# Four raw buffers for the receptance panels, mixes inside the second solution, and another order in attention

## The chip, the cores and the metric

The program runs on eight cores of one Trainium2 chip. Each core has five engines with a queue of instructions each: TensorE (PE, with its weight loads as PEld), VectorE (DVE), ScalarE (ACT), GpSimd (POOL) and SyncE (SP), which only issues transfers here. Transfers run on the core's 16 DMA engines. The metric is the device time of one launch in microseconds, that of the slowest core.

## The reference

One inference step of two layers, in f32: RWKV-7 time mixing, then attention over a sliding window with a sink, each followed by a squared-ReLU MLP. A prompt of 1024 tokens and 8 samples of one token go through it. Cut to the parts that the change touches:

```python
# layer 0, time mixing: the inputs of the scan
prev = jnp.concatenate([shift_prev[:, None, :], h[:, :-1]], axis=1)
xr, xw, xk, xv, xa, xg = [h + (prev - h) * mix[i] for i in range(6)]
r, k, v = xr @ w_r, xk @ w_k, xv @ w_v          # receptance, key, value
...
bonus = jnp.sum(r_h * k_h * r_k, axis=-1, keepdims=True) * v_h
out = ((y + bonus).reshape(B, S, D) * g) @ w_o  # y from the scan over the tokens
# layer 1, attention (16 heads, 4 key heads, window 128)
scores = einsum(q, k) * HEAD_DIM ** -0.5
scores = where(mask, scores, -inf)
m = maximum(max(scores), sink)
p = exp(scores - m)
p = p / (sum(p) + exp(sink - m))
o = einsum(p, v)
```

The scan over the tokens is done by chunks of 64 tokens. For it each chunk and head has a system with a unit triangular matrix, which is solved ahead of the scan.

## The kernel before

Every core takes keys and values of the whole prompt through the first layer, so that it can run the scan to its own 128 tokens; from receptance on it carries only the last 256 tokens and the 8 samples (264 columns, `near`), from the scan on its own tokens and two of the samples. The program has an input side (`stage_front`, `stage_loras`, `stage_kvr`), a barrier of all engines, and then the scan with the tail (`stage_tail`): the panels of both output projections, both MLPs and attention's key, value and query. In each stage there is one function per engine, and the order in which it is written is the order in which that engine works; engines meet by semaphores only.

**`stage_kvr`** goes over 24 weight panels `p` of 128 x 1024 f32 (512 KB): 0 to 7 make the keys, 8 to 15 (`V0` on) the values, 16 to 23 (`R0` on) receptance, all in `DB` = 8 blocks of 128 columns. For each panel:
- SyncE loads it into `raw[:, p % 2]` (`weights`, L1087 to L1089), one of two buffers, which the trace calls `kvr_raw`. `need_low` makes it wait until the low part of the panel two earlier has been made. The queue also carries the stores `store_v` and `store_tok` (values, and values by token), `store_r` and `store_bv` (receptance and bonus), and `first_chunks`, which loads the first chunks of the scan (`first_AR`, `first_BK`).
- ScalarE copies it rounded to fp32r, `high(p)` into `wH` (L1433). The rest, `wL`, is made by GpSimd up to panel 17 (L1248) and by VectorE from panel 18 on (L1707).
- TensorE multiplies: three products per block (high by high, high by low, low by high). A receptance panel is 24 matmuls (`receptance`).
- VectorE's `scaled(q)` takes the result of receptance block `q` from PSUM; `sums` on TensorE and `bonus` on VectorE follow.

The inputs of the panels are mixed by `Blend`: ScalarE's `keep` scales one source, VectorE's `mix` (L769, L770) adds the other, from `blend.hx`, a buffer with two places; `high` (ScalarE) and `low` (VectorE, L780) split the mix in two. Each mix adds 2 to `s_xm`; after the last of 16 it stands at 32, which is `4 * DB`.

The systems of the chunks are solved in two halves `g`. GpSimd loads the half (`systems_in`); VectorE eliminates in 30 steps (`forward(g)`, L1644 and L1646) and sets the diagonal with a memset; GpSimd sends the rows to memory (`rows_out`, L1231) and loads them back in another order (`columns_in`, L1238: one transfer for half 0, four for half 1), both into `ZX`, which the trace calls `solved`; VectorE turns the corners (`turn_corners(g)`, L1657). Then TensorE's `left(j)` and `right(j)` and ScalarE's copies `left_out` and `right_out` make the rest of the inverse, in steps `corners(m)` that stand between the receptance panels (`CORNERS`).

**Attention** stands in `stage_tail` behind the last query panel ("q", 7). TensorE: `queries` (for the rotation), `scores(0)`, `sample_scores`, `scores(1)`, then the transposes `turn(r)` (L2645), the products `values(r)` and those of the sample. `r` are two groups of eight heads, whose scores lie in the PSUM banks `acc` and `aux`. VectorE: `masked(r)` adds the mask and finds the maximum (L2959, L2962), `normal(r)` divides by the sum (L2966, L2969; for group 1 the same is written out, L3035 to L3038). ScalarE: `exps(r)` (L2757), `turned_out(r)`, and two copies that put the cached keys, transposed by TensorE at the head of `sample_scores`, into `KT`.

## Time and profile before

| what | before |
|---|---|
| times of three runs | 1155.94, 1162.58, 1162.71 us |
| median | 1162.58 us |
| the profiled execution | 1165.56 us, its span 1163.8 us (core 3, the slowest) |
| spans of the other cores | 1134.8 to 1160.1 us |
| granted TensorE clock of core 3, mean | 0.891 |
| busy, of the span | PE 966.5 us (83%), DVE 625.9 us (54%), ACT 472.5 us (41%), POOL 118.2 us (10%) |
| moved by DMA | 247.49 MB, mean 213 GB/s |
| of it the two queues that bring instructions | 79 packets with 1.29 MB, 24 packets with 0.20 MB |

All times inside the profile are microseconds from the first instruction of core 3's span. `stage_kvr` ends on core 3 at 474.7; attention's first exponentials start at 979.0, and the panels of the second output projection follow at 1005.9. Lines such as L1433 are those of the kernel before. The share of busy time is a mean over stages that have different limits, so what bounds the stretch around the change is read from that stretch.

### The profile page before, as it was taken

Reading aid. Unit: us, or ns where it says so; the run is one execution under the profiler, and the core shown is the slowest. Engines: PE = TensorE matmul, PEld = TensorE weight load, DVE = VectorE, ACT = ScalarE, POOL = GpSimd, SP = SyncE. Lnnn points to the kernel's source line nnn. Section 1 sums busy time; section 2 is a strip of 40 time slices with the busy share of each in tenths; the row PEclk is TensorE's granted clock in tenths of the full one; section 3 lists DMA queues with packets and bytes.
Section 4 is the critical chain, followed back from the end, with each engine's and each line's share of the span. In section 5 each row is a group of like instructions: output and inputs, shape, how many; then the busy total and the mean of one; then the engine's idle time right before and its main releaser. Section 6 shows DMA issues by size and latency. Waiting matters only on the chain.

```text
span 1163.8 us, 23355 instructions; the slowest of 8 cores (1134.8 to 1163.8 us)
## 1 busy us (share of the span) xinstructions
PE 966.5 (83%) x9796; PEld 867.2 (75%) x9796; DVE 625.9 (54%) x1113; ACT 472.5 (41%) x825; POOL 118.2 (10%) x110
## 2 busy tenths in 40 slices
PE   5478899987979677677668679999999885889996
PEld 3276589987979667555467677898988884689996
DVE  2654839779389924235245777555555635221223
ACT  5246957667322424323133345443534433320001
POOL 0351203112212210000002310000000000000000
PEclk9777999998999887889889878999999987878998
DMA  9951778997865794599977386758586422168874
GB/s 295 246 183 53 259 234 228 254 262 202 214 213 186 185 265 139 134 292 303 252 160 207 116 291 236 277 211 301 206 325 241 159 97 84 66 194 277 266 264 131
DMA packets 180309, 247.49 MB, mean 213 GB/s; under 512 B 76752, under 2 KB 142980, under 8 KB 173422
## 3 DMA queue, kind: packets, MB, share of 16 engines
q1 hardware_dynamic: 165948, 197.13, 55.5%
q10 hardware_dynamic: 10146, 27.84, 7.8%
q0 software_dynamic: 4112, 21.04, 5.6%
q8 instruction: 79, 1.29, 0.5%
q14 instruction: 24, 0.20, 0.1%
HBM read 199.80 MB, written 46.43 MB: 212 GB/s over the span
## 4 chain that ended last, share of the span: by engine, by line
PE 42%; DVE 6%; DMA 4%; ACT 2%; SPq 2%; issue 1%; POOL 0%; DVEq 0%; ACTq 0%
PE t_acc L2583 13%; PE t_acc L2565 7%; PE t_acc L2567 6%; PE t_acc L2566 6%; DMA c_AG<-scr_At 3%; PE c_pG L2000 2%; PE c_pU L2000 1%; PE t_aux L326 1%; SPq L1924 1%; PE c_pD L2000 1%; PE c_pA L2000 1%; DMA c_panels<-in_ada_w 1%; ACT t_S L2757 1%; ACT c_W L2156 1%; DVE t_wL L2452 1%
## 5 line engine op out<-in xcount | busy, mean ns | idle before, releaser
L1395 PE MATMUL kvr_acc<-hxH,kvr_wH 128*128 128x344 f32 x312 | 103.2, 331 | 4.5 <-ACT kvr_work L1442 3.2
L2445 ACT ACTIVATE t_wH<-c_panels 128x1024 fp32r<-128x1024 f32 x76 | 79.8, 1050 | 52.9 <-PE t_acc L2567 52.9
L1396 PE MATMUL kvr_acc<-hxL,kvr_wH 128*128 128x344 f32 x312 | 99.9, 320 | 0.0
L1397 PE MATMUL kvr_acc<-hxH,kvr_wL 128*128 128x344 f32 x312 | 99.9, 320 | 0.0
L2565 PE MATMUL t_acc<-t_AL,t_wH 128*128 128x258 f32 x320 | 93.5, 292 | 6.0 <-DVE t_AL L2843 5.0
L2452 DVE TENSOR_TENSOR t_wL<-c_panels,t_wH 128x1024 fp32r<-128x1024 f32 x76 | 93.3, 1229 | 0.9 <-ACT t_wH L2445 0.9
L2567 PE MATMUL t_acc<-t_AH,t_wL 128*128 128x258 f32 x320 | 92.2, 288 | 0.0
L2566 PE MATMUL t_acc<-t_AH,t_wH 128*128 128x258 f32 x320 | 91.9, 287 | 0.0
L2565 PE MATMUL t_acc<-t_HL,t_wH 128*128 128x258 f32 x288 | 85.8, 298 | 6.5 <-DVE t_HL L2927 6.5
L2566 PE MATMUL t_acc<-t_HH,t_wH 128*128 128x258 f32 x288 | 84.7, 294 | 0.0
L2583 PE MATMUL t_acc<-t_H,c_panels 128*128 128x130 f32 x640 | 82.3, 297 | 2.8 <-DVE t_H L2918 2.8
L2567 PE MATMUL t_acc<-t_HH,t_wL 128*128 128x258 f32 x288 | 84.6, 294 | 0.0
L2583 PEld LDWEIGHTS t_acc<-t_H,c_panels 128*128 128x128 f32 x640 | 81.7, 213 | 3.1 <-issue 3.0
L2862 DVE TENSOR_TENSOR t_smp<-t_acc,mod 128x2 f32<-128x2 f32 x80 | 12.7, 158 | 117.1 <-PE t_acc L2583 62.4
L2750 ACT ACTIVATE t_pos<-t_acc 128x258 f32<-128x258 f32 (+1 forms) x64 | 21.3, 333 | 131.2 <-PE t_acc L2583 101.8
L2565 PEld LDWEIGHTS t_acc<-t_AL,t_wH 128*128 128x128 f32 x320 | 62.3, 195 | 13.5 <-issue 6.8
L2565 PEld LDWEIGHTS t_acc<-t_HL,t_wH 128*128 128x128 f32 x288 | 58.8, 204 | 9.9 <-issue 8.6
L1395 PEld LDWEIGHTS kvr_acc<-hxH,kvr_wH 128*128 128x128 f32 x312 | 58.8, 188 | 6.6 <-issue 5.3
L2566 PEld LDWEIGHTS t_acc<-t_AH,t_wH 128*128 128x128 f32 x320 | 62.3, 195 | 0.0
L2567 PEld LDWEIGHTS t_acc<-t_AH,t_wL 128*128 128x128 f32 x320 | 62.2, 194 | 0.0
L2583 PE MATMUL t_acc<-t_G,c_panels 128*128 128x130 f32 x512 | 60.2, 281 | 0.0
L2583 PEld LDWEIGHTS t_acc<-t_G,c_panels 128*128 128x128 f32 x512 | 59.9, 197 | 0.0
(440 smaller groups left out, 2258.2 us busy)
## 6 DMA issues: line engine op xcount, KB each, us to landing
c_panels<-in_tail_panels SPq DMA_DIRECT2D x78, 1024.0 KB, 6.1
t_ada_ring<-in_ada_w SPq DMA_DIRECT2D x24, 1024.0 KB, 7.9
c_panels<-in_ada_w ACTq DMA_DIRECT2D x16, 1024.0 KB, 9.8
ada_ring<-in_ada_w SPq DMA_DIRECT2D x8, 1024.0 KB, 15.2
scr_BK<-kvr_work SPq DMA_DIRECT2D x32, 256.0 KB, 5.8
hx_saved<-hx SPq DMA_DIRECT2D x8, 516.5 KB, 3.7
kvrb_hx<-hx_saved ACTq DMA_DIRECT2D x8, 516.5 KB, 6.3
scr_A<-lora_oa POOLq DMA_DIRECT2D x8, 516.0 KB, 4.0
```

The costliest lines, as they stand in the source:

```text
L1395: pe.matmul(out, wH[:, s, b, :], net.HH[:, b, t], start=(b == 0), stop=False)
L1396: pe.matmul(out, wH[:, s, b, :], net.HL[:, b, t], start=False, stop=False)
L1397: ins = pe.matmul(out, wL[:, s, b, :], net.HH[:, b, t], start=False, stop=(b == DB - 1))
L2000: return pe.matmul(out, lhsT, rhs, start=start, stop=stop, skip_group_check=True, tile_position=(64 * k, 64 * m))
L2445: act.activation(wH[:, t], ring[:, r, u % 2], ACT.Copy).then_inc(s_whi, 1)
L2452: dve.tensor_tensor(wL[:, t], ring[:, r, u % 2], wH[:, t].bitcast(F32), ALU.subtract).then_inc(s_wlo, 1)
L2565: pe.matmul(out, wH[:, t, k, :], xL[:, k, :], start=(k == 0), stop=False)
L2566: pe.matmul(out, wH[:, t, k, :], xH[:, k, :], start=False, stop=False)
L2567: ins = pe.matmul(out, wL[:, t, k, :], xH[:, k, :], start=False, stop=(k == DB - 1))
L2583: ins = pe.matmul(out, ring[:, pair % RING, u % 2, k, :], x[:, k, c], start=(k == 0), stop=(k == DB - 1))
L2750: act.activation(pos[:, n % 3, 0:w], acc[u % 4][:, 0:w], ACT.Relu).then_inc(s_pos, 1)
L2862: dve.tensor_tensor(smp[:, n % 2, :], acc[u % 4][:, w - NS:w], gate[:, m, 1:1 + NS], ALU.mult).then_inc(s_smp, 1)
```

## The change

Three things are changed.

1. Receptance panels 18, 19, 22 and 23 get two raw buffers of their own (`more`), in the place of `blend.hx`, which is no longer read once the last two mixes are done. SyncE issues 18, 19 and 20 at place 16 of its loop and then 21, 22 and 23 at places 17, 18 and 19, four ahead of their use, where each panel was issued two ahead. 18 and 19 wait for the last mix (`s_xm` at 32), the later ones for the low part of the panel four earlier.
2. On VectorE the mixes 6 and 7 for receptance move from behind the second solution into its steps 20 and 21; the low parts 0 to 2 move into step 25, 3 to 5 into step 28, and 6 and 7 stay behind it.
3. In attention the transposes of the cached keys move to ("q", 3) and their copies to ("q", 4); TensorE makes the sample's scores ahead of group 0's; VectorE's order becomes the sample's mask, both masks, then the divisions; ScalarE's `exps(1)` goes ahead of `turned_out(0)`.

```diff
@@ -1043,7 +1043,7 @@
 
-        s_raw = [sem("raw0"), sem("raw1")]
+        s_raw, s_more = [sem("raw0"), sem("raw1")], [sem("more0"), sem("more1")]
         s_high, s_low, s_lowR, s_done, s_free, s_freeR, s_used = sem("high"), sem("low"), sem("lowR"), sem("done"), sem("free"), sem("freeR"), sem("used")
@@ -1062,6 +1062,17 @@
 
+        more = blend.hx[:].rearrange("p s t -> p (s t)")[:, 0:2 * DB * 128].rearrange("p (s k m) -> p s k m", s=2, k=DB)
+        in_more = lambda p: p >= R0 + 2 and (p - R0) % 4 >= 2
+
+        def raw_of(p):
+            return (more if in_more(p) else raw)[:, p % 2]
+
+        def loaded_raw(p):
+            if in_more(p):
+                return s_more[p % 2], 16 * ((p - R0 - 2) // 4 + 1)
+            return s_raw[p % 2], 16 * (p // 2 if p < R0 + 2 else R0 // 2 + 1)
+
         def done_before(p):
@@ -1085,8 +1096,11 @@
             def weights(p):
-                need_low(sp, p - 2)
-                sp.dma_start(raw[:, p % 2], panel(p)).then_inc(s_raw[p % 2], 16)
+                if R0 + 2 <= p < R0 + 4:
+                    sp.wait_ge(blend.s_xm, 4 * DB)
+                else:
+                    need_low(sp, p - 2 if p < R0 + 2 else p - 4)
+                sp.dma_start(raw_of(p), panel(p)).then_inc(loaded_raw(p)[0], 16)
 
@@ -1174,8 +1188,13 @@
             for p in range(NP):
-                if 0 < p < NP - 2:
+                if 0 < p < R0:
                     weights(p + 2)
+                if p == R0:
+                    weights(p + 2)
+                    weights(p + 3)
+                if R0 <= p < NP - 4:
+                    weights(p + 4)
                 if 2 <= p < DB:
@@ -1428,9 +1447,9 @@
             def high(p):
-                act.wait_ge(s_raw[p % 2], 16 * (p // 2))
+                act.wait_ge(*loaded_raw(p))
                 act.wait_ge(s_done, done_before(p - 1))
-                act.activation(wH[:, p % 2], raw[:, p % 2], ACT.Copy).then_inc(s_high, 1)
+                act.activation(wH[:, p % 2], raw_of(p), ACT.Copy).then_inc(s_high, 1)
 
@@ -1631,7 +1650,7 @@
 
-            def forward(g, aside):
+            def forward(g, aside, lows={}):
 
@@ -1646,6 +1665,8 @@
                         blend.mix(dve, DB + b)
+                    for b in lows.get(s, ()):
+                        blend.low(dve, DB + b)
                 dve.wait_ge(s_z, 60 * g + 60)
@@ -1691,10 +1712,8 @@
             forward(0, {(0, 8): [2], (0, 9): [3]})
-            forward(1, {(1, 3): [4], (1, 4): [5]})
+            forward(1, {(1, 3): [4], (1, 4): [5], (1, 20): [6], (1, 21): [7]}, {25: (0, 1, 2), 28: (3, 4, 5)})
             for b in range(6, DB):
-                blend.mix(dve, DB + b)
-            for b in range(DB):
                 blend.low(dve, DB + b)
@@ -1704,7 +1723,7 @@
                     dve.wait_ge(s_high, p - 1)
-                    dve.tensor_tensor(wL[:, p % 2], raw[:, p % 2], wH[:, p % 2].bitcast(F32), ALU.subtract).then_inc(s_lowR, 1)
+                    dve.tensor_tensor(wL[:, p % 2], raw_of(p), wH[:, p % 2].bitcast(F32), ALU.subtract).then_inc(s_lowR, 1)
                 if q == 2:
@@ -2623,12 +2642,14 @@
 
-            def sample_scores():
+            def cached_keys():
                 pe.wait_ge(s_cache, 32)
...
                 ins.then_inc(s_kt, 1)
+
+            def sample_scores():
                 pe.wait_ge(s_ktev, 2)
@@ -2690,10 +2711,12 @@
                     keys_and_values()
+                if (kind, m) == ("q", 3):
+                    cached_keys()
                 if (kind, m) == ("q", DB - 1):
                     queries()
+                    sample_scores()
                     scores(0)
-                    sample_scores()
                     scores(1)
@@ -2806,16 +2829,17 @@
                     act.activation(vrow[:], aux[3][0:NS, 0:256], ACT.Copy).then_inc(s_vev, 1)
-                if (kind, m) == ("q", DB - 1):
+                if (kind, m) == ("q", 4):
                     act.wait_ge(s_kt, 1)
...
                     act.activation(KT[:, :, WIN:WIN + 1], K[:, :, NEAR:NEAR + 1], ACT.Copy).then_inc(s_ktev, 1)
+                if (kind, m) == ("q", DB - 1):
                     exps(0)
...
                     act.activation(R[:], R[:], ACT.Exp, bias=nm1[:], accum_out=den1[:]).then_inc(s_e1, 1)
+                    exps(1)
                     turned_out(0)
-                    exps(1)
                     act.wait_ge(s_t1, 1)
@@ -3026,11 +3050,11 @@
                     rotate_queries()
+                    sample_masked()
                     masked(0)
-                    sample_masked()
+                    masked(1)
                     normal(0)
                     sample_normal()
-                    masked(1)
                     dve.wait_ge(s_e, 2)
...
                     dve.wait_ge(s_dr, 3)
```

SyncE's queue from the store of value block 6 on. `kvr_raw` and `kvrb_hx` are the places of panels (`kvrb_hx` is `blend.hx`), `scr_V` and `scr_Vc` the stores of values, `scr_Rt` and `scr_BV` those of receptance and bonus. Before:

```order
L1135 DMA scr_V<-kvr_work 128x8x128
L1136 DMA scr_V<-kvr_work 8x128
L1089 DMA kvr_raw<-in_rw_wr 128x8x128
L1130 DMA scr_Vc<-kvr_work 128x264
L1135 DMA scr_V<-kvr_work 128x8x128
L1136 DMA scr_V<-kvr_work 8x128
L1141 DMA kvr_work<-scr_Vc 128x6x264
L1089 DMA kvr_raw<-in_rw_wr 128x8x128
L1135 DMA scr_V<-kvr_work 128x8x128
L1136 DMA scr_V<-kvr_work 8x128
L1148 DMA scr_Rt<-kvr_work 128x264
L1152 DMA scr_BV<-kvr_work 128x264
```

The same place after:

```order
L1149 DMA scr_V<-kvr_work 128x8x128
L1150 DMA scr_V<-kvr_work 8x128
L1103 DMA kvrb_hx<-in_rw_wr 128x8x128 x2
L1103 DMA kvr_raw<-in_rw_wr 128x8x128
L1144 DMA scr_Vc<-kvr_work 128x264
L1149 DMA scr_V<-kvr_work 128x8x128
L1150 DMA scr_V<-kvr_work 8x128
L1155 DMA kvr_work<-scr_Vc 128x6x264
L1103 DMA kvr_raw<-in_rw_wr 128x8x128
L1149 DMA scr_V<-kvr_work 128x8x128
L1150 DMA scr_V<-kvr_work 8x128
L1162 DMA scr_Rt<-kvr_work 128x264
```

Three panels (18, 19, 20) stand where one (18) stood, and the next is 21 where it was 19. Further down the queue before has panels 20 and 21 each behind a bonus, and the first chunks ahead of panel 22:

```order
L1152 DMA scr_BV<-kvr_work 128x264
L1089 DMA kvr_raw<-in_rw_wr 128x8x128
L1148 DMA scr_Rt<-kvr_work 128x264
L1152 DMA scr_BV<-kvr_work 128x264
L1162 DMA first_AR<-scr_At 128x8x128
L1163 DMA first_BK<-scr_BK 128x8x256
L1089 DMA kvr_raw<-in_rw_wr 128x8x128
```

After:

```order
L1166 DMA scr_BV<-kvr_work 128x264
L1103 DMA kvrb_hx<-in_rw_wr 128x8x128
L1162 DMA scr_Rt<-kvr_work 128x264
L1166 DMA scr_BV<-kvr_work 128x264
L1176 DMA first_AR<-scr_At 128x8x128
L1177 DMA first_BK<-scr_BK 128x8x256
```

The panels there are 22 and 23, and none stands behind the first chunks any more.

VectorE at the end of the second solution, before (`L769` and `L770` are a mix, `L780` a low part):

```order
L1644 TENSOR_TENSOR kvr_work<-solved 128x60
L1646 TENSOR_TENSOR solved<-solved,kvr_work 128x2x30
L1650 MEMSET solved 128x64
L769 SCALAR_TENSOR_TENSOR kvr_work<-kvrb_hx,param,kvr_work 128x256
L770 SCALAR_TENSOR_TENSOR kvr_work<-sprev,param,kvr_work 128x8
L769 SCALAR_TENSOR_TENSOR kvr_work<-kvrb_hx,param,kvr_work 128x256
L770 SCALAR_TENSOR_TENSOR kvr_work<-sprev,param,kvr_work 128x8
L780 TENSOR_TENSOR hxL<-kvr_xm,hxH 128x264 x3
L780 TENSOR_TENSOR hxL<-kvr_work,hxH 128x264 x5
L1657 STREAM_TRANSPOSE kvr_work<-solved 32x2048 x2
```

After:

```order
L1665 TENSOR_TENSOR solved<-solved,kvr_work 128x2x28x3
L780 TENSOR_TENSOR hxL<-kvr_work,hxH 128x264 x3
L1663 TENSOR_TENSOR kvr_work<-solved 128x116
L1665 TENSOR_TENSOR solved<-solved,kvr_work 128x2x29x2
L1663 TENSOR_TENSOR kvr_work<-solved 128x60
L1665 TENSOR_TENSOR solved<-solved,kvr_work 128x2x30
L1671 MEMSET solved 128x64
L780 TENSOR_TENSOR hxL<-kvr_work,hxH 128x264 x2
L1678 STREAM_TRANSPOSE kvr_work<-solved 32x2048 x2
```

Two low parts are left between the solution's memset and `turn_corners(0)`, which is the last row.

VectorE in attention, before (`t_acc` and `t_aux` are the banks of the groups and of the sample's scores, `t_R` the sample's rows, `t_den` the sums):

```order
L2959 SCALAR_TENSOR_TENSOR t_S<-t_acc,t_mask 128x2x256 x4
L2962 TENSOR_REDUCE t_nm<-t_S 128x8
L2978 TENSOR_SCALAR t_R<-t_aux 32x129 x4
L2981 TENSOR_REDUCE t_nm<-t_R 128x1
L2966 RECIPROCAL t_den<-t_den 128x8
L2969 TENSOR_TENSOR t_S<-t_S,t_den 128x8x256
L2985 RECIPROCAL t_den<-t_den 128x1
L2987 TENSOR_SCALAR t_R<-t_R,t_den 128x130
L2959 SCALAR_TENSOR_TENSOR t_S<-t_aux,t_mask 128x2x256 x4
L2962 TENSOR_REDUCE t_nm<-t_S 128x8
L3035 RECIPROCAL t_den<-t_den 128x8
L3038 TENSOR_TENSOR t_S<-t_S,t_den 128x8x256
```

After:

```order
L3002 TENSOR_SCALAR t_R<-t_aux 32x129 x4
L3005 TENSOR_REDUCE t_nm<-t_R 128x1
L2983 SCALAR_TENSOR_TENSOR t_S<-t_acc,t_mask 128x2x256 x4
L2986 TENSOR_REDUCE t_nm<-t_S 128x8
L2983 SCALAR_TENSOR_TENSOR t_S<-t_aux,t_mask 128x2x256 x4
L2986 TENSOR_REDUCE t_nm<-t_S 128x8
L2990 RECIPROCAL t_den<-t_den 128x8
L2993 TENSOR_TENSOR t_S<-t_S,t_den 128x8x256
L3009 RECIPROCAL t_den<-t_den 128x1
L3011 TENSOR_SCALAR t_R<-t_R,t_den 128x130
L3059 RECIPROCAL t_den<-t_den 128x8
L3062 TENSOR_TENSOR t_S<-t_S,t_den 128x8x256
```

The second group's mask now stands right behind the first's, ahead of the first division.

## Rows read from the trace of the kernel before

**Rows 1.** Windows: us; busy (x) PE, PEld, DVE, ACT, POOL; clock, DMA, GB/s.

```profile
392.00:401.50 9.50, 0.39 (x3) 0.11 (x1) 8.80 (x25) 1.93 (x6) 0.00 (x0) 0.72 0.58 174
420.00:430.00 10.00, 5.95 (x64) 5.82 (x62) 2.91 (x6) 3.41 (x5) 4.17 (x4) 0.51 0.99 237
430.00:440.00 10.00, 3.89 (x137) 3.43 (x137) 2.01 (x2) 3.00 (x5) 0.00 (x0) 0.84 0.83 210
```

**Rows 2.** Waits from 380 to 480: us in all, how many, the longest.

```profile
ACT kvr_wH L1433 <- DMA kvr_raw<-in_rw_wr: 25.5, 3, 10.6
```

**Rows 3.** Timeline, ScalarE: start, duration, engine, operation; in brackets idle time before, its releaser.

```profile
436.90 1.06 ACT L1433 ACTIVATE kvr_wH<-kvr_raw 128x1024 fp32r<-128x1024 f32 x1 [10.63 <-DMA kvr_raw<-in_rw_wr]
...
456.36 1.06 ACT L1433 ACTIVATE kvr_wH<-kvr_raw 128x1024 fp32r<-128x1024 f32 x1 [7.17 <-DMA kvr_raw<-in_rw_wr]
```

**Rows 4.** Timeline, SyncE's queue.

```profile
445.19 0.32 SPq L1152 DMA_DIRECT2D scr_BV<-kvr_work  x1
...
447.05 3.01 SPq L1089 DMA_DIRECT2D kvr_raw<-in_rw_wr  x1
```

**Rows 5.** Timeline, VectorE.

```profile
381.51 2.86 DVE L1644 TENSOR_TENSOR kvr_work<-solved 128x480 f32<-128x480 f32 x1
...
402.00 1.80 DVE L780 TENSOR_TENSOR hxL<-kvr_work,hxH 128x264 fp32r<-128x264 f32 x5
403.84 4.63 DVE L1657 STREAM_TRANSPOSE kvr_work<-solved 32x2048 f32<-32x2048 f32 x2
...
439.13 4.63 DVE L1657 STREAM_TRANSPOSE kvr_work<-solved 32x2048 f32<-32x2048 f32 x2
...
474.29 0.43 DVE L1674 TENSOR_TENSOR kvr_work<-kvr_ps,kvr_work 128x264 f32<-128x264 f32 x1 [1.86 <-PE kvr_ps L1303]
```

**Rows 6.** Timeline, GpSimd.

```profile
381.46 2.39 POOL L1248 TENSOR_TENSOR kvr_wL<-kvr_raw,kvr_wH 128x1024 fp32r<-128x1024 f32 x1 [7.98 <-ACT kvr_wH L1433]
...
402.60 3.44 POOL L1248 TENSOR_TENSOR kvr_wL<-kvr_raw,kvr_wH 128x1024 fp32r<-128x1024 f32 x1 [18.75 <-ACT kvr_wH L1433]
406.00 0.57 POOL L1231 DMA_DIRECT2D scr_T<-solved  x1
419.56 4.62 POOL L1238 DMA_DIRECT2D solved<-scr_T  x4 [12.99 <-DMA scr_T<-solved]
```

**Rows 7.** Tile `solved`, 422.8 to 424.5: the last two of four loads.

```profile
L1238 POOL DMA_DIRECT2D solved<-scr_T x2: 1156/1160/1165, 421.9 to 423.0; - x2
...
DMA to landing us min/median/max: 11.4/12.0/12.7
```

**Rows 8.** Timeline, VectorE of core 7.

```profile
440.02 4.63 DVE L1657 STREAM_TRANSPOSE kvr_work<-solved 32x2048 f32<-32x2048 f32 x2 [0.43 <-DMA solved<-scr_T]
```

**Rows 9.** Timeline, TensorE.

```profile
456.93 1.28 PE L1334 MATMUL kvr_pM<-solved,kvr_work 32*32 32x32 f32 x41 [3.66 <-issue]
```

**Rows 10.** Windows as in rows 1.

```profile
447.50:450.60 3.10, 3.10 (x34) 3.06 (x27) 0.08 (x1) 1.64 (x3) 0.00 (x0) 1.00 0.96 276
...
456.90:465.10 8.20, 8.18 (x149) 8.11 (x149) 3.70 (x6) 6.28 (x10) 0.00 (x0) 0.54 0.21 67
```

**Rows 11.** The chain that ended last, through attention: start, duration, what.

```profile
979.01 4.06 ACT t_S L2757 x16
...
986.04 2.49 DVE t_S L2959 x4
...
995.20 2.30 DVE t_S L3038
997.55 3.34 PE t_aux L2645 x16
```

**Rows 12.** Timeline, TensorE in attention.

```profile
985.67 2.69 PE L2645 MATMUL t_acc<-const,t_S 128*128 128x128 f32 x16 [1.93 <-DVE t_S L2969]
...
997.55 0.69 PE L2645 MATMUL t_aux<-const,t_S 128*128 128x128 f32 x2 [4.19 <-DVE t_S L3038]
```

**Rows 13.** DMA issues from 372 to 373: count, KB each, median us to landing.

```profile
solved<-scr_T POOLq DMA_DIRECT2D x1, 2048.0 KB, 21.8
```

## The prediction, made before the changed kernel was run

> **What bounds the kernel now.** I read the windows over the end of the input side first, then the waits there, then the timelines of the queues and engines in it, last the chain of waits through attention. Core 3 is the slowest core, so its rows carry the sum.
>
> TensorE is busy 5.95 and 3.89 of 10 us in the two windows from 420 to 440 while the DMA engines are at 0.99 and 0.83; from 392 to 401.5 it does nothing, and the DMA engines are at 0.58 [rows 1]. So receptance is starved by transfers, and right before it there is room for transfers. Three copies on ScalarE wait 25.5 us for raw panels [rows 2]. Panels 20 and 22 make it wait 10.63 and 7.17 us [rows 3]. Panel 22 is late because SyncE stands behind the store of a bonus: that store goes out at 445.19, the panel at 447.05 [rows 4]. SyncE issues in the written order, so a panel waits for whatever stands ahead of it.
>
> Which wait ends last? Panel 20 releases `wL` of panel 20, and VectorE goes straight from it into `turn_corners(1)` at 439.13; that ends at 443.76, and everything until the last bonus at 474.29 hangs on it [rows 5]. But `turn_corners(1)` also needs the second solution's rows back from memory. GpSimd sends them out at 406.00, behind its own `wL`, and asks for them in four pieces from 419.56 on [rows 6]. The fourth is issued at 423.0 and lands 12.7 us later, at 435.7 [rows 7]. On core 3 only 439.13 - 435.7 = 3.4 us lie between the two releasers. On core 7 they coincide: there `turn_corners(1)` already waits 0.43 us for this load and starts at 440.02 [rows 8]. The panel waits add up to 25.5 us, but most of that is not to be had.
>
> **The change part by part.**
>
> *Six panels earlier.* Panels 18 to 20 are issued together as soon as the last two mixes are done, 22 and 23 up to two places ahead. The first three are 1.5 MB in a stretch that has room [rows 1]; they land long before use. Nothing in this adds work for an engine. On SyncE `store_v(7)` and `store_tok(6)` are queued behind the two that are now issued ahead of them; the second waits for ScalarE's `turned(6)` anyway, and the first is read back only by `load_rV(0)`, which waits for all low parts. So the new wait for the mixes costs nothing while SyncE is free by about 400; held for longer, it would delay `store_tok(6)`, then `turned(7)`, then `high(18)`.
>
> *Mixes and low parts inside the solution.* The same two mixes and six of the eight `low` instructions (1.80 us for five [rows 5]) run inside the second solution and not after it. VectorE has the same work up to `turn_corners(0)`, which now starts at 403.84 [rows 5], so this alone moves nothing behind it. TensorE may start panel 16 sooner, but its result is taken only after `turn_corners(0)`: no gain.
>
> *What follows them.* ScalarE's last two `high` and then `wH` of panel 17 no longer wait for the solution's end, so GpSimd's `wL` of panel 17, now 402.60 to 406.04 [rows 6], moves some 6 us forward, into the solution. Where GpSimd ran a `wL` at 381.46 for 2.39 us, VectorE's step beside it took 2.86 us [rows 5, 6]. The block can't be longer than those 2.39; I charge 2.2 us. `turn_corners(0)` then starts at 406.0. The solution's last memset stands two low parts ahead of that, 2 x 0.36, at 405.3, and GpSimd, free by then, stores the rows at 405.3 against 406.00: 0.7 us earlier.
>
> The row is told by the Trainium skill too (SBUF — State Buffer, "SBUF: two separate sides"): GpSimd and a VectorE instruction with two SBUF inputs take their shared port as a lock, and the loser waits for the whole instruction. This speaks against the change and the trace agrees at 381.51; without it the first term below would be 6.5.
>
> *First term: `turn_corners(1)`.* Every `wL` up to panel 20 comes without waiting for a panel, so VectorE waits for the solution's rows. While these go out and come back, panels 21, 22 and 23 are in flight where 19, 20 and 21 were: the same bytes, and one store of v less, since it goes out before. So store and load take what they take now, 29.7 us from 406.00 to 435.7 [rows 6, 7], and the load ends at 435.0; `turn_corners(1)` starts 439.13 - 435.0 = 4.1 us earlier. I take 4.3, a little for the store that has left. Bounds: 1 us, as on core 7, where only the earlier store counts [rows 8], and 8 us, without the lock and with a load 2 us quicker.
>
> *Second term: from there to the end of receptance.* Now 443.76 to 474.72, 30.96 us. In it TensorE stands 3.66 us at 456.93 before a `right` whose semaphores were long there; the view calls it issue [rows 9]. The DMA engines were full just before (0.96 from 447.5 on), and the next 8.2 us ran at a granted clock of 0.54, with the half level of 1.2 GHz for most of it [rows 10]. I read the gap as TensorE's own instructions queued behind 2.5 MB: the first chunks for the scan and panels 22 and 23, all issued from 445 on [rows 4]. In the changed kernel the panels are in by then and the chunks have landed when the same code comes, so the gap goes: 3.66 us, and of the slow stretch 8.2 x (1 - 0.54) = 3.8 us at most. Against it, TensorE rests before `sums(3)`, having done panel 20 early, and starts there at the low level: I charge 2.0, half of that 3.8. ScalarE's 7.17 us for panel 22 disappear under the same gap and give nothing more. 3.66 + 3.8 - 2.0 = 5.5 us. Bounds 0.5, gap kept, and 7.5.
>
> *Third term: attention.* Now the second mask starts at 986.04, long after the first group's exponentials began at 979.01 [rows 11]. Changed, it follows the first one; with the sample's scores ahead, which push the first group by about 1 us (an estimate), it starts at 980.0. From its start to the second multiply are 995.20 - 986.04 = 9.16 us, so the multiply ends at 989.2 + 2.3 = 991.5 instead of 997.50. But TensorE doesn't get there: `turn(0)` waits for `normal(0)`, which now stands behind the second mask (done 9.16 - 4.06 = 5.1 us after 980.0) and takes 2.3 as the other multiply: 987.4, against 985.67. `turn(0)` to `sample_turn` hold TensorE for 997.55 - 4.19 - 985.67 = 7.7 us [rows 12], up to 0.65 more if the sixteen transposes take 3.34 (cold, as the second sixteen) and not 2.69 [rows 11, 12]. So the second sixteen start at 995.1 to 995.8, not 997.55. The two transposes of the cached keys move from under VectorE's mask to between two query panels, where TensorE has no gap: 2/16 of 3.34, 0.4 us. I take 1.5 us; bounds -0.4, all but the transposes lost, and 5.6, TensorE not in the way. ScalarE's copies of the first transposes now stand behind `exps(1)`, which ends at 989.0 while the last transposes end past 990: hidden.
>
> Sum: 4.3 + 5.5 + 1.5 = 11.3 us. The scan starts behind a barrier of all engines, so what receptance wins, the end wins. The profiled execution took 1165.56 us, 3.0 above the median of 1162.58; 1165.56 - 11.3 = 1154.3, and against the median **1151.3 us**.
>
> **The rivals.** *The gap stays* (0.25): instructions are fetched in time, the gap has another cause, and the second term is 0.5: 6.3 us, 1156.3. For it: its waits are not visible in the profile; against it, the full DMA engines. Beside it, the Trainium skill (Runtime: NRT & Kernel Launch, "Instruction fetch mechanics") says blocks of instructions are fetched by DMA ahead of use and the crossing is mostly hidden; the 3.66 us are not hidden.
>
> *No lock, quick load* (0.15): GpSimd hits the run of low parts, where it waited itself (3.44 against 2.39 us [rows 6]), and the load has less beside it: 8 + 6.5 + 2 = 16.5 us, 1146.
>
> *It doesn't do what it says* (0.07): SyncE is held at the three panels, and they land when they do now; only attention's 1.5 us and some panels 22 and 23 are won: 1160.
>
> *Slower* (0.05): the panels now issued at about 420 and 422 go ahead of the solution's four loads. The first solution's rows, loaded beside other large loads, took 21.8 us [rows 13] and not 12.7. That is 9.1 us more, `turn_corners(1)` at 444.1, 5 us later than now; with the gap kept and attention at its lower end, 1162.6 + 5 - 0.5 + 0.4 = 1167. It decides from a load 4.1 us longer on.
>
> **How the numbers follow.** The forecast has the remaining 0.48, from 9 to 14 us (1148.5 to 1153.5). Leaving out the slowest case and the outer halves of the early and the late one gives 1145 to 1159. A change under 1% (11.6 us) can hardly be told from none here. The forecast lies just short of it: 0.27 of its 0.48, since its terms reach further up than down, and the quick case, 0.15, are faster: 0.42. Slower by over 1% is 0.04 of the last case; the rest, 0.54, is within 1%.
>
> **What would show it.** No wait of ScalarE for panels 19, 20, 22; one VectorE step of the second solution near 2.8 us beside GpSimd; `turn_corners(1)` waiting for the load of `solved`, some 4 us earlier; no issue gap before `right(4)`; the two mask groups back to back and the second transposes 2 us earlier. I am wrong if the load lands after 439, or if the end of receptance comes less than 6 us sooner.

## The result and the profile after

The changed kernel takes 1151.97 us (median of 8 runs, 1143.42 to 1154.35) against 1157.29 us before (8 runs, 1152.38 to 1162.93): ratio 0.994, 95% interval 0.9916 to 0.9965, so 6.9 us less (4.1 to 9.7). The forecast was 11.3 us less, and 11.3 lies outside this interval. A second measurement, below, gave 0.9923 (0.9899 to 0.9946), which is 8.9 us.

The profiled execution took 1154.35 us, its span 1152.6 us on core 1. The two spans can't simply be subtracted: in the execution before, core 3 had a mean granted clock of 0.90 in the last stage, which neither core 1 there nor the changed kernel shows. So stages are compared, each from a start of its own.

Windows, before: core 3, and in the second fence core 1 (us; busy and count of PE, PEld, DVE, ACT, POOL; clock; DMA share; GB/s):

```profile
1040.00:1150.00 110.00, 110.00 (x901) 110.00 (x901) 22.98 (x120) 9.11 (x32) 0.00 (x0) 0.90 0.78 259
```

```profile
1030.00:1120.00 90.00, 90.00 (x807) 90.00 (x807) 20.83 (x109) 8.32 (x30) 0.00 (x0) 1.00 0.89 282
```

**The waits**, after, core 1, 380 to 485 (us in total, times, longest):

```profile
DVE kvr_work L1678 <- DMA solved<-scr_T: 11.0, 1, 11.0
...
ACT kvr_wH L1452 <- DMA kvr_raw<-in_rw_wr: 3.0, 1, 3.0
```

Of the 25.5 us that ScalarE waited for panels [rows 2], 3.0 are left, ahead of panel 17 (0 to 1.5 on the other cores); VectorE waits 11.0 us in `turn_corners(1)` for the solution's rows.

SyncE's queue on the same core, answering to [rows 4]; the two rows are panels 18 and 19, and 20:

```profile
401.38 1.86 SPq L1103 DMA_DIRECT2D kvrb_hx<-in_rw_wr  x2
403.29 1.67 SPq L1103 DMA_DIRECT2D kvr_raw<-in_rw_wr  x1
```

Windows of the same core, answering to [rows 1]: ahead of receptance, and twice in it.

```profile
396.50:406.50 10.00, 6.85 (x35) 6.27 (x33) 9.59 (x21) 4.96 (x9) 1.79 (x1) 0.74 0.95 261
424.00:434.00 10.00, 7.51 (x217) 6.56 (x216) 4.04 (x7) 3.42 (x5) 3.87 (x4) 1.00 1.06 267
434.00:444.00 10.00, 6.93 (x93) 6.65 (x92) 1.80 (x1) 3.41 (x5) 0.00 (x0) 0.66 0.87 212
```

The stretch ahead of receptance, which had room at 0.58, is full at 0.95; TensorE is busy 7.51 and 6.93 us of 10 and not 5.95 and 3.89.

**The solution**, after, core 1, VectorE's timeline (start, duration; in brackets the idle time before and its releaser), answering to [rows 5]:

```profile
404.99 2.45 DVE L1663 TENSOR_TENSOR kvr_work<-solved 128x116 f32<-128x116 f32 x1
407.48 0.28 DVE L1665 TENSOR_TENSOR solved<-solved,kvr_work 128x116 f32<-128x116 f32 x1
...
409.21 4.64 DVE L1678 STREAM_TRANSPOSE kvr_work<-solved 32x2048 f32<-32x2048 f32 x2
...
442.20 4.63 DVE L1678 STREAM_TRANSPOSE kvr_work<-solved 32x2048 f32<-32x2048 f32 x2 [11.01 <-DMA solved<-scr_T]
...
478.76 0.43 DVE L1695 TENSOR_TENSOR kvr_work<-kvr_ps,kvr_work 128x264 f32<-128x264 f32 x1 [1.86 <-PE kvr_ps L1322]
```

GpSimd's timeline of the same core, answering to [rows 6]:

```profile
404.70 2.60 POOL L1267 TENSOR_TENSOR kvr_wL<-kvr_raw,kvr_wH 128x1024 fp32r<-128x1024 f32 x1 [13.75 <-ACT kvr_wH L1452]
...
408.88 0.57 POOL L1250 DMA_DIRECT2D scr_T<-solved  x1 [1.57 <-DVE solved L1671]
```

The product at 404.99 takes 2.45 us beside GpSimd's `wL` of 2.60, the sum of the same size right behind it 0.28. On this core the rows need 442.20 - 408.88 = 33.3 us to go out and come back, and the load lands at 442.2; on core 7 they need 26.4 (402.19 to 428.63).

**Behind `turn_corners(1)`.** Windows from its end to the last bonus, core 3: before, then after:

```profile
443.76:474.72 30.96, 26.46 (x728) 24.15 (x726) 10.53 (x24) 13.60 (x22) 0.00 (x0) 0.83 0.46 136
```

```profile
438.23:469.55 31.32, 27.85 (x722) 25.32 (x722) 10.63 (x25) 13.62 (x22) 0.00 (x0) 0.78 0.34 104
```

The DMA share falls from 0.46 to 0.34, the clock from 0.83 to 0.78, and the length stays. TensorE's timeline on core 3 after has a gap as in [rows 9] too, shorter and at other code, behind the third product of panel 22:

```profile
453.87 0.29 PE L1396 MATMUL kvr_acc<-hxH,kvr_wL 128*128 128x264 f32 x1
455.96 0.59 PE L1394 MATMUL kvr_acc<-hxH,kvr_wH 128*128 128x264 f32 x1 [1.80 <-issue]
```

**Attention**, after: VectorE's timeline on core 1, with both masks in a row ahead of the first division,

```profile
977.49 2.48 DVE L2983 SCALAR_TENSOR_TENSOR t_S<-t_acc,t_mask 128x512 f32<-128x512 f32 x4 [2.11 <-PE t_acc L2642]
980.00 2.29 DVE L2986 TENSOR_REDUCE t_nm<-t_S 128x8 f32<-128x2056 f32 x1
982.22 2.47 DVE L2983 SCALAR_TENSOR_TENSOR t_S<-t_aux,t_mask 128x512 f32<-128x512 f32 x4
984.72 2.29 DVE L2986 TENSOR_REDUCE t_nm<-t_S 128x8 f32<-128x2056 f32 x1
986.93 0.19 DVE L2990 RECIPROCAL t_den<-t_den 128x8 f32<-128x8 f32 x1
```

and core 3, TensorE's timeline, answering to [rows 12]; the query products began at 948.87:

```profile
971.61 3.31 PE L2666 MATMUL t_acc<-const,t_S 128*128 128x128 f32 x16 [9.68 <-DVE t_S L2993]
975.61 1.94 PE L2674 MATMUL t_acc<-t_PT,t_Vt 128*64 128x512 f32 x8 [0.69 <-ACT t_PT L2787]
...
977.76 1.91 PE L2666 MATMUL t_aux<-const,t_S 128*128 128x128 f32 x16
...
985.06 1.13 PE L2602 MATMUL t_acc<-t_O,c_panels 128*128 128x130 f32 x8 [1.51 <-ACT t_O L2793]
```

The second sixteen transposes no longer wait and take 1.91 us, against 4.19 us of waiting and 3.34 of work [rows 11, 12]. The eight products ahead of them take 1.94 us at a granted clock of 1.00. Before, on the same core, they ran at 0.50 and took 3.69:

```profile
989.05 3.69 PE L2653 MATMUL t_acc<-t_PT,t_Vt 128*64 128x512 f32 x8 [0.69 <-ACT t_PT L2764]
```

The table has means over eight cores, each core by its own timeline. S to T: from the end of the first solution's memset to the start of `turn_corners(1)`. T to B: from its end to the end of the last bonus. Gap: TensorE's idle time in T to B that has no visible releaser; it stands at one or two places of the instructions (below), and the sum is given. Low: what the granted clock takes from T to B, the sum of time x (1 - clock). Q to O: from the query products to the first product of the second output projection. For `second_mask_late` and `late_22` only cores 0 to 3 are used, since the other die ran at a lower granted clock in these profiles.

| kernel | S to T | T to B | gap | low | Q to O | ratio (95% interval) |
|---|---|---|---|---|---|---|
| before | 75.7 | 30.8 | 3.5 | 4.8 | 43.6 | 1 |
| after | 71.1 | 31.4 | 1.8 | 6.8 | 37.0 | 0.994 (0.9916 to 0.9965) |
| after_again | 70.7 | 31.8 | 2.3 | 6.9 | 37.3 | 0.9923 (0.9899 to 0.9946) |
| receptance_only | 69.9 | 31.2 | 1.9 | 6.6 | 42.3 | 0.9953 (0.9923 to 0.9984) |
| attention_only | 75.4 | 30.8 | 3.4 | 4.7 | 36.5 | 0.9953 (0.9929 to 0.9977) |
| mixes_only | 73.3 | 31.2 | 4.0 | 4.5 | 42.0 | 0.998 (0.995 to 1.0011) |
| panels_only | 73.1 | 30.7 | 2.4 | 4.6 | 42.2 | 1.000 (0.9965 to 1.0034) |
| second_mask_late | 69.4 | 31.6 | 1.8 | 6.8 | 44.2 | 0.9975 (0.9918 to 1.0031) |
| chunks_late | 75.3 | 29.2 | 2.1 | 3.7 | 41.8 | - |
| warm | 69.7 | 32.1 | 3.4 | 5.7 | 36.9 | - |
| late_21 | 71.9 | 29.4 | 3.0 | 6.4 | 37.2 | 0.9936 (0.9868 to 1.0003) |
| late_22 | 73.7 | 24.1 | 2.7 | 6.6 | 37.0 | 0.9868 (0.9812 to 0.9925) |
| late_22_again | 74.1 | 23.4 | 2.5 | 5.8 | 37.0 | 0.9886 (0.9856 to 0.9915) |

`chunks_late` and `warm` have one execution each to go by, and so no ratio. Q to O of an unchanged attention is 41.8 to 42.3 us in four profiles and 43.6 in that of before. On a single core it is some 41.5, or some 44 where the last products ran at the low level; before has six cores of the second kind, the others at most two.

### The profile page after: what moved, and what is told of

It reads as the page before. It is cut to its first block, busy times and chain, and to the rows that moved or that the text cites. A ratio compares the mean times of both kernels' runs of the same rounds, so it can differ in the third digit from the quotient of the medians.

```text
span 1152.6 us, 23355 instructions; the slowest of 8 cores (1131.7 to 1152.6 us)
## 1 busy us (share of the span) xinstructions
PE 953.0 (83%) x9796; PEld 854.2 (74%) x9796; DVE 627.1 (54%) x1113; ACT 471.9 (41%) x825; POOL 117.0 (10%) x110
## 4 chain that ended last, share of the span: by engine, by line
PE 42%; DVE 6%; SPq 3%; DMA 3%; issue 2%; ACT 2%; POOL 0%; DVEq 0%; ACTq 0%
PE t_acc L2602 13%; PE t_acc L2584 7%; PE t_acc L2585 6%; PE t_acc L2586 6%; SPq L1943 2%; DMA c_AG<-scr_At 2%; PE c_pG L2019 2%; PE c_pU L2019 1%; PE t_aux L326 1%; PE c_pD L2019 1%; PE c_pA L2019 1%; DMA scr_Ys<-step_y 1%; SPq L1950 1%; DVE t_wL L2471 1%; ACT c_W L2175 1%
## 5 line engine op out<-in xcount | busy, mean ns | idle before, releaser
L2584 PE MATMUL t_acc<-t_HL,t_wH 128*128 128x258 f32 x288 | 83.2, 289 | 8.1 <-DVE t_HL L2951 8.1
L2585 PE MATMUL t_acc<-t_HH,t_wH 128*128 128x258 f32 x288 | 82.1, 285 | 0.0
L2586 PE MATMUL t_acc<-t_HH,t_wL 128*128 128x258 f32 x288 | 81.9, 284 | 0.0
L2602 PE MATMUL t_acc<-t_H,c_panels 128*128 128x130 f32 x640 | 75.0, 280 | 2.9 <-DVE t_H L2942 2.9
L2602 PEld LDWEIGHTS t_acc<-t_H,c_panels 128*128 128x128 f32 x640 | 74.3, 195 | 3.1 <-issue 3.1
L2584 PEld LDWEIGHTS t_acc<-t_HL,t_wH 128*128 128x128 f32 x288 | 55.4, 192 | 11.5 <-issue 10.2
L1415 PEld LDWEIGHTS kvr_acc<-hxL,kvr_wH 128*128 128x128 f32 x312 | 60.1, 193 | 0.6
L1416 PEld LDWEIGHTS kvr_acc<-hxH,kvr_wL 128*128 128x128 f32 x312 | 60.0, 192 | 0.0
```

Of the source, the lines that this page charges most:

```text
L1415: pe.matmul(out, wH[:, s, b, :], net.HL[:, b, t], start=False, stop=False)
L1416: ins = pe.matmul(out, wL[:, s, b, :], net.HH[:, b, t], start=False, stop=(b == DB - 1))
L2584: pe.matmul(out, wH[:, t, k, :], xL[:, k, :], start=(k == 0), stop=False)
L2585: pe.matmul(out, wH[:, t, k, :], xH[:, k, :], start=False, stop=False)
L2586: ins = pe.matmul(out, wL[:, t, k, :], xH[:, k, :], start=False, stop=(k == DB - 1))
L2602: ins = pe.matmul(out, ring[:, pair % RING, u % 2, k, :], x[:, k, c], start=(k == 0), stop=(k == DB - 1))
```

## The experiments

**attention_only and receptance_only** are the change cut in two, at the border between `stage_kvr` and `stage_tail`; no other edit.

> Only the attention part of the change, receptance as before. Theory A (read from the two traces): attention is the larger part; from the query products to the second output projection 43.5 us become about 37, so the ratio is 0.9945 (6.5 us). Theory B (the prediction as it stood): attention gives 1.5 us, ratio 0.9987. The receptance stretch stays as before: turn_corners(1) starts about 75.7 us after the first solution's memset.

> Only the receptance part, attention as before. Theory A: turn_corners(1) starts 4.6 us earlier against the first solution's memset (71.1 and not 75.7 us), and the stretch from its end to the last bonus stays 31 us, so about 4 us in all, ratio 0.9965. Theory B (the prediction): 9.8 us, ratio 0.9915, with the stretch behind turn_corners(1) at 25.5 us.

Both measured 0.9953, some 5.4 us each (1.9 to 8.9 for receptance, 2.7 to 8.2 for attention). Attention's Q to O goes to 36.5, from 43.6 before and from 42 in the other profiles with the old attention; receptance shortens S to T by 5.7 and leaves T to B where it was. Theory B, the sizes of the prediction, is refuted for both parts: attention gives three to four times what it was priced at by the time measured, the end of receptance nothing.

**mixes_only and panels_only** cut the receptance part again: the first has the line below and `forward` with its lows, but two raw buffers; the second the four buffers and the old line.

```diff
-            forward(1, {(1, 3): [4], (1, 4): [5]})
+            forward(1, {(1, 3): [4], (1, 4): [5], (1, 20): [6], (1, 21): [7]}, {25: (0, 1, 2), 28: (3, 4, 5)})
```

> Only the mixes and low parts inside the second solution, two raw buffers as before. Theory A: panel 20 still releases turn_corners(1), which starts 75 to 76 us after the first solution's memset; ratio 1.000, within 1 us. Rival: the earlier store of the solution's rows is what counts, and the time falls by 2 us or more.

> Only the four raw buffers, mixes and low parts behind the second solution as before; the three panels then wait until the last mix, some 6 us longer. Theory A: turn_corners(1) waits for the solution's rows and not for a panel, and starts 2 to 4 us earlier than before; 2 to 4 us in all, ratio 0.997. Rival: with the mixes late SyncE is held, the panels run beside the store of the rows and delay it, and nothing is won or it is slower.

Each alone shortens S to T by some 2.5 us (2.4 and 2.6), together they do by 4.6 to 5.7; in total time neither alone can be told from nothing. For the mixes this is neither what theory A said, that nothing would move, nor its rival: on no core does `turn_corners(1)` wait for the rows there. Their effect has another place, SyncE's queue ahead of panel 19. Before, core 3:

```profile
405.52 0.36 SPq L1135 DMA_DIRECT2D scr_V<-kvr_work  x1
...
407.75 0.64 SPq L1089 DMA_DIRECT2D kvr_raw<-in_rw_wr  x1
```

and in mixes_only, core 3:

```profile
399.65 0.36 SPq L1135 DMA_DIRECT2D scr_V<-kvr_work  x1
...
403.96 0.36 SPq L1141 DMA_DIRECT2D kvr_work<-scr_Vc  x1
404.36 0.54 SPq L1089 DMA_DIRECT2D kvr_raw<-in_rw_wr  x1
```

Before, the queue stood behind `store_tok(6)` (L1135), which waited 9.8 us for ScalarE's copy `turned(6)`, and panel 19 went out at 45.1 us after the end of the first solution's memset (407.75 - 362.67). With the mixes inside the solution that copy comes earlier, the queue is then held by the last low part on VectorE (3.2 us ahead of L1141), and panel 19 goes out at 43.2 (404.36 - 361.14). Over eight cores this is 44.7 and 43.3 us, and panel 20, the next one, lands 2.2 us earlier (71.1 against 73.3).

panels_only shows the opposite order. There SyncE issues the three panels only after the mixes, `store_tok(6)` stands behind them, and ScalarE's `turned(7)`, which stands ahead of `high(18)`, waits for it on all eight cores, 6.8 to 13.9 us. Core 3, ScalarE's waits from 404 to 423:

```profile
ACT kvr_work L1507 <- DMA scr_V<-kvr_work: 13.9, 1, 13.9
```

So only two of eight cores wait for the rows at all: the low parts of 18 to 20 come too late on the others. This is the path that the prediction named for a SyncE that is held for longer, and theory A's wait for the rows holds on these two cores only.

**second_mask_late** is the changed kernel with the order of the masks and of `exps(1)` undone:

```diff
                     masked(0)
-                    masked(1)
                     normal(0)
                     sample_normal()
+                    masked(1)
...
-                    exps(1)
                     turned_out(0)
+                    exps(1)
```

> The changed kernel, with the second group's mask behind both divisions and its exponentials behind the first transposes' copies, as before; cached keys and the sample's scores stay early. Theory A: the order of the masks carries attention's gain; from the query products the second transposes come at 33 us again and the second output projection at 41 to 43, so the ratio goes back to 0.9995 of the receptance part alone, 0.995. Rival (early cached keys and sample's scores carry it): 37 to 39 us, ratio 0.991.

Q to O goes back to 44.2 us: the order of the masks, with `exps(1)` that follows it, carries all of attention's gain. The early keys and the sample's scores carry none. TensorE's timeline of core 0 shows both halves of it:

```profile
965.16 3.67 PE L2666 MATMUL t_acc<-const,t_S 128*128 128x128 f32 x16 [8.94 <-DVE t_S L2993]
...
976.92 3.67 PE L2666 MATMUL t_aux<-const,t_S 128*128 128x128 f32 x16 [5.08 <-DVE t_S L3062]
...
982.95 3.43 PE L2674 MATMUL t_aux<-t_PT,t_Vt 128*64 128x512 f32 x8
```

With the second mask late TensorE rests 5.08 us ahead of the second transposes, and runs these and the last values at the low level or partly so: 3.67 us at a granted clock of 0.50 and 3.43 at 0.56. In the changed kernel there is no rest, and on core 3 both run at 2.4 GHz, a granted clock of 1.00: 1.91 us (above) and 1.94.

**chunks_late** is the kernel before with the scan's first chunks, 1.5 MB, moved off the place ahead of panel 22:

```diff
-                if 19 <= p:
-                    first_chunks(p - 19)
+                if 22 <= p:
+                    first_chunks(4 * (p - 22))
```

> The kernel before, with the first chunks for the scan (1.5 MB) loaded three places later on SyncE, behind the last panel and not ahead of panel 22. Theory A (the gap without a visible wait is the supply of instructions, made longer by these transfers): the gap at instruction 187 modulo 256 ahead of the rest of right(4) shrinks from 3.4 us to the 1.5 to 2 us that the changed kernel shows, and does not go; ScalarE waits less than 5 us for panel 22. Rival (transfers have no part in it): it stays at 3 us or more. Rival (nothing but transfers makes it): it goes.

TensorE's timeline, core 3:

```profile
453.19 1.66 PE L1334 MATMUL kvr_pM<-solved,kvr_work 32*32 32x32 f32 x55 [1.52 <-issue]
```

The gap ahead of the same 55 products is 1.52 us where it was 3.66 [rows 9]; over eight cores, at this place alone, 1.6 against 3.4. It shrinks and does not go, as theory A had it. The DMA engines are nearly idle in it now, with a share of 0.06 at most, where before it was 1.03 to 1.15. ScalarE waits at most 2.5 us for panel 22. T to B falls by 1.6 us; the barrier behind it takes 0.9 longer (5.9 against 5.0 from the last bonus to the scan's first memset). The one execution of it, 1152.62 us beside a median of 1152.40 before, says nothing of the whole time.

That the gap is the supply of instructions is inferred from where it stands. Counted from the program's start over all of TensorE's instructions in the profile (weight loads, products and waits), it is ahead of instruction 6331 on all eight cores before, and ahead of 6588, 6331 or both after: 24 x 256 + 187 and 25 x 256 + 188, where the order of a weight load and the product beside it shifts the count by one. The same holds for the whole program: all 118 idle stretches of TensorE over 0.8 us without a visible releaser, 58 before and 60 after on the eight cores together, stand at a remainder of 187 or 188. The page of before counts 79 packets on the queue q8, and TensorE has 9796 weight loads, 9796 products and 663 waits, 20,255 in all, which is 79.1 x 256; so I take this queue for the one that carries TensorE's instructions. In the gap of core 3 before, 453.3 to 456.9, one packet is moved on it, while the others take all of the 16 engines (DMA queues: packets, MB, share):

```profile
q1 hardware_dynamic: 1927, 1.14, 110.2%
q8 instruction: 1, 0.02, 2.0%
```

**warm** is the changed kernel with 24 products more (48 instructions) ahead of `sums(3)`, whose result is thrown away:

```diff
+                    if p == R0 + 4:
+                        freed(p + 1, 2)
+                        for i in range(24):
+                            pe.matmul(acc[:, 2, 0:RN], wH[:, s, i % DB, :], net.HH[:, i % DB, near], start=True, stop=True)
                     sums(p - R0 - 1)
```

> The changed kernel with 24 extra products of 264 columns on TensorE, whose result is thrown away, while it waits for turn_corners(1). Theory A (the end pays for TensorE's rest): the granted clock behind turn_corners(1) rises, the loss to the low level there falls from 6.8 us to about 4, and the stretch of 31.4 us to 28 to 29. The gap without a visible wait stays on the same place modulo 256 instructions, and so falls at other code, since 48 instructions stand ahead of it. Rival (the gap belongs to a wait of receptance panel 22): it stays behind the third product of that panel.

The stretch became no shorter: 32.1 us against 31.4. The low level's loss fell from 6.8 to 5.7, the gaps rose by 1.5, and on two of the eight cores the extra products ran past the wait. So that the rest before `sums(3)` costs 2 us is not shown by this run. What it does show is the gap's place: all its gaps stand at the same remainders, 187 or 188, and so at other code, in core 1 within a corner step and not behind the third product of panel 22:

```profile
454.05 0.58 PE L1342 MATMUL kvr_pM<-kvr_work,solved 32*32 32x32 f32 x14 [1.50 <-issue]
```

**late_21 and late_22** put work into the time for which VectorE now waits for the rows (6.5 to 11.0 us) and TensorE ahead of `sums(3)` (1.2 to 5.8 us). `turn_corners(1)` comes one or two places later, and the corner steps that need it behind panel 21 or 22. For late_22:

```diff
-        CORNERS = {R0 + 1: (0,), R0 + 2: (1,), R0 + 3: (2,), R0 + 4: (3,), R0 + 5: (4, 5), R0 + 6: (6,), R0 + 7: (7, 8)}
+        CORNERS = {R0 + 1: (0,), R0 + 2: (1,), R0 + 3: (2,), R0 + 6: (3,), R0 + 7: (4, 5, 6, 7, 8)}
...
-                if q == 2:
+                if q == 4:
                     turn_corners(1)
```

> The changed kernel with turn_corners(1) one place later on VectorE (behind the low part of panel 21) and the corner steps that need it behind receptance panel 21. Theory A (behind turn_corners(1) TensorE's own work at the low clock sets the end, not the panels): panel 21 is multiplied while the solution's rows are still on the way, and the 31.4 us from the end of turn_corners(1) to the last bonus become 25 to 27; ratio to the kernel before 0.989 to 0.991. Rival (corner steps and ScalarE's copies set the end): they stay at 30 or more, ratio 0.994.

> As the run before, but turn_corners(1) behind the low part of panel 22, and all corner steps that need it behind panels 22 and 23, five of them in a row. Theory A with the instruction supply as a limit: each corner step is a block of 256 instructions on TensorE, and steps in a row wait 1.5 to 3 us per block, so the stretch is 24 to 28 us, hardly less than with panel 21 alone. Without that limit: 20 to 22 us, ratio 0.986.

late_21 is at 29.4 us, between the theories, and its time can't be told from the changed kernel's. late_22 gave 0.9868 (0.9812 to 0.9925) without the changed kernel beside it; the second time it was timed beside the changed kernel:

> turn_corners(1) behind panel 22 again, timed beside the changed kernel: its input side was 3.6 to 4.4 us shorter from the first solution's memset to the last bonus, so a ratio 0.003 to 0.004 below that of the changed kernel, 0.987 to 0.990.

> The changed kernel again, beside the next run. By the parts (0.9953 each for receptance and attention alone) the ratio would be 0.9906; the first measurement gave 0.994 with 0.9916 to 0.9965. If the two parts add, 0.990 to 0.993; if one hides the other, 0.995 or more.

late_22_again measured 0.9886 (0.9856 to 0.9915), the changed kernel beside it 0.9923 (0.9899 to 0.9946). The 0.9923 of the changed kernel lies in the range named for parts that add, 0.990 to 0.993, with an interval that reaches beyond it; the first measurement, 0.994, lay between that range and its rival. So whether the two parts, 5.4 us each alone, add in full is not settled. late_22 beats the kernel before; against the changed kernel it is ahead in both measurements, by 0.004 here, with intervals that overlap. In the trace `turn_corners(1)` starts 3 us later and the rest is 8 us shorter. The limit that theory A named shows, TensorE's timeline of core 1 in late_22_again:

```profile
452.01 0.91 PE L1341 MATMUL kvr_pM<-kvr_work,solved 32*32 32x32 f32 x46 [1.39 <-issue]
...
455.64 1.43 PE L1341 MATMUL kvr_pM<-kvr_work,solved 32*32 32x32 f32 x46 [1.58 <-issue]
```

Two gaps of some 1.5 us, 256 instructions apart, among corner steps in a row. They are 2.5 us in all on the mean, and the stretch, 24.1 and then 23.4 us, came out at the lower end of the 24 to 28 us of theory A and above the 20 to 22 of its rival: the limit is there, and it is smaller than was expected.

## Why the prediction came near in its total and was wrong in two of its three terms

The time fell by 6.9 us, in the second measurement by 8.9 (0.0077 x 1152.4), where 11.3 was forecast. Both are inside the range that was given, 1145 to 1159 us, which is 3.6 to 17.6 us less than the 1162.58 it was reckoned from, but short of the 9 to 14 us that the forecast itself named. That 1151.97 us stands so close to the 1151.3 forecast is chance too: the kernel before measured 1157.29 here, 5.3 less than the median used. By the table the three terms are 4.6, -0.6 and 5 to 6.6 us, where 4.3, 5.5 and 1.5 stood: the sum came near by two errors of opposite sign, which is luck. They add up to 9 to 10.6 us on the mean of the cores, and the whole time, that of the slowest core, fell by less. The prediction also said when it would be wrong: if the load landed after 439, or if the end of receptance came less than 6 us sooner. On core 1 the load landed at 442.2, and S to B, the end of receptance against the first solution, came only 4 us sooner (107.1 against 111.1 on the mean, `turn_corners(1)` included). By its own sign the account of receptance was wrong. The rival in which the gap stays named 6.3 us in all; its half us for the second term was close, but its sum held the same 1.5 for attention, so its agreement with the first measurement is no evidence for it.

*Panels early, SyncE free:* right. ScalarE waits for none of panels 18 to 23 on core 1, the slowest.

*The `wL` of panel 17 inside the solution:* right. A step beside it took 2.45 us; `turn_corners(0)` starts 1.7 us later against the first solution (42.8 and not 41.1 us, mean), priced 2.2. The Trainium skill (SBUF — State Buffer, "SBUF: two separate sides") states that of a GpSimd instruction and a VectorE one with two SBUF inputs the first to start holds the shared port for its whole length and the other waits. The row above agrees: 2.45 us beside the 2.60 of `wL`, against 0.28 without it. That the mixes alone move nothing behind them was wrong by 2.4 us: the path from `turned(6)` over `store_tok(6)` to panel 19 on SyncE's queue was overlooked.

*First term, `turn_corners(1)`:* right in the new releaser, and the size came out by parts of other sizes: 4.3 forecast, 4.6 measured (71.1 against 75.7). VectorE waits there for the load, as was said. The rows leave 0.8 us earlier (0.7 was priced), the store and load take 1.3 us less (28.6 against 29.8 on the mean, priced at 0.2), and the two releasers lay 2.5 us apart on the mean of the cores where core 3's 3.4 was taken. What was not seen is how far the load differs between cores: S to T is 68.7 to 75.9 us after, 74.9 to 76.5 before. On core 1, the slowest one, nothing was won there. The rows come back latest on cores 0 and 1 (31.6 and 33.3 us, 26.2 to 29.1 on the others). These two also issue panels 18 to 20 latest, and their ScalarE waits 9 us for `store_tok(6)`, as in panels_only; whether the one makes the other is not shown.

*Second term, the end of receptance:* wrong, 5.5 us forecast, -0.6 measured. The step that failed is "the chunks have landed when the same code comes, so the gap goes", and the 3.8 us of the slow stretch with it. The gap's cause was right in part: transfers lengthen it. On six of the eight cores the chunks had landed 1.5 to 2.9 us before the code at 6331, and the gap there went. But on these six a gap of 1.3 to 1.9 us now stands one block later, at 6588, with the DMA engines nearly idle (a share of 0.04 at most). On cores 1 and 2 the chunks landed only 0.2 and 0.5 us before the code, and 1.5 and 2.9 us remain at the old place. So 1.6 of 3.5 us went on the mean. And the low clock does not belong to that gap alone: TensorE now rests before `sums(3)` as well as in a gap, and the clock takes 6.8 us where it took 4.8, not 3 as the terms 3.8 and 2.0 would have left. The two changes cancel. The Trainium skill (Runtime: NRT & Kernel Launch, "Instruction fetch mechanics") calls the cost of crossing from one block of 256 instructions to the next mostly hidden. These runs differ: where TensorE took the 256 instructions ahead of the gap in 2.0 to 2.6 us, it then stood for 1.2 to 1.9 us with few transfers beside it (chunks_late, after) and for 2.6 to 5.0 with full DMA engines (before).

*Third term, attention:* the sign and the order of events were right, the size was not: 1.5 forecast, 5.4 measured with this part alone, and 6.6 between the two profiles, of which some 1.5 belong to the profile of before (43.6 against some 42 in the others). The first transposes come 1.4 us later, as priced (1.7). From these to the second transposes 7.7 us were taken from the rows of before, whose work ran partly at the low level, and nothing was taken off behind them. With no rest in between, TensorE does it in 6.9 us (mean, 11.9 before with its rest), so that the second transposes come 3.6 us earlier and not 1.5; and everything behind takes 7.5 us and not 10.4. That the gain is near the bound of 5.6 us has another reason than the bound had: TensorE was in the way as was said, and took less time for the same work.

## What to carry to other kernels

A duration read from a stretch in which the engine had just rested can be a price at the low level; here sixteen transposes took 3.67 us behind a rest of 5.08 us and 1.91 without it. If a change takes the rest away, price the work behind it at both levels. A transfer that is no longer waited for is worth only the distance to the next releaser, and the work that stands behind the new wait can be moved ahead of it, as late_22 does. An idle stretch without a visible releaser whose place follows the count of instructions, as here in `warm`, points to the code and not to the data: taking the transfers away shortened it from 3.4 to 1.6 us and did not remove it.

## What the runs showed that was not expected

The supply of TensorE's instructions is a limit of its own here: where TensorE took 256 of them in 2.0 to 2.6 us, it stopped for 0.8 to 1.9 us at the end of the block with little else in the queues (chunks_late, after, late_22_again). And one kernel's cores differ in the same load by 7 us (26.2 to 33.3 us from the store of the solution's rows to their return, in one execution). This may be why the time of the slowest core gains less than the mean of the cores; no run shows it. How the clock's loss is shared between the two rests in T to B stays open: `warm` took one away and won nothing.
